# Eight tiles of w_down copied to fp16 in DRAM during the first down pass and loaded from there in the second

**Profile.** How to read it: one execution, slowest core, us unless ns; L and a number is a source line. 1 busy time by engine, 2 the same in 40 slices (tenths; PEclk the granted TensorE clock), 3 DMA queues, 4 the chain that set the end, 5 groups by cost and what they waited for, 6 DMA issues and landing times.

```text
span 3077.0 us, 41184 instructions; the slowest of 8 cores (3026.2 to 3077.0 us)
## 1 busy us (share of the span) xinstructions
PE 2944.9 (96%) x14114; PEld 1380.8 (45%) x14244; DVE 1467.7 (48%) x2154; ACT 1021.4 (33%) x1791; POOL 124.5 (4%) x239
## 2 busy tenths in 40 slices
PE   5999999999798999999999999999999999699997
PEld 2445544444344544444444444444444444244446
DVE  6414122744663122533676545333336677565647
ACT  2212244133332343034665555555411112111133
POOL 0000000000000000000000000000000000000000
PEclk9789999999899999999999999999999999899998
DMA  7546766667885656434998676666756675995674
GB/s 167 100 71 91 119 104 131 147 141 176 188 193 93 113 96 151 83 79 87 206 214 177 126 177 143 127 134 132 172 96 133 137 164 110 182 203 106 138 153 164
DMA packets 187162, 424.99 MB, mean 138 GB/s; under 512 B 19408, under 2 KB 113872, under 8 KB 157008
## 3 DMA queue, kind: packets, MB, share of 16 engines
q0 software_dynamic: 33840, 245.91, 47.6%
q1 hardware_dynamic: 116256, 142.89, 15.6%
q10 hardware_dynamic: 36864, 33.57, 3.2%
HBM read 588.47 MB, written 71.30 MB: 214 GB/s over the span
## 4 chain that ended last, share of the span: by engine, by line
PE 86%; DMA 6%; DVE 3%; issue 2%; SPq 2%; ACT 1%; DVEq 0%; ACTq 0%; POOL 0%; POOLq 0%
PE pb L525 42%; PE pb L329 35%; PE pb L606 3%; PE pb L534 2%; PE pb L378 2%; DMA out<-rowH 2%; DMA rowH<-h_keep 1%; DMA slot<-w_in 1%; SPq L1587 1%; DMA rowX<-x 1%; PE pb L341 1%; DMA f<-x 1%; DVE pt L943 1%; DMA pB<-pBp 0%; PE pb L356 0%
## 5 line engine op out<-in xcount | busy, mean ns | idle before, releaser
L329 PE MATMUL pb<-u,slot 128*128 128x512 bf16 x4311 | 978.4, 387 | 14.9 <-ACT gsa L678 7.5
L329 PEld LDWEIGHTS pb<-u,slot 128*128 128x128 bf16 x4416 | 437.6, 99 | 547.2 <-issue 93.6
L525 PE MATMUL pb<-rawH,wslot 128*128 128x512 f16 x1952 | 445.6, 381 | 3.2 <-ACT qp L819 3.1
L819 ACT ACTIVATE qp<-pb 128x512 f32<-128x512 f32 x342 | 202.8, 593 | 670.7 <-PE pb L525 657.9
L525 PE MATMUL pb<-rawU,wslot 128*128 128x512 f16 x1696 | 384.2, 379 | 0.1
L943 DVE TENSOR_TENSOR qp<-qp,pb 128x512 f32<-128x512 f32 x192 | 131.9, 687 | 385.7 <-ACT qp L819 239.6
L525 PEld LDWEIGHTS pb<-rawH,wslot 128*128 128x128 f16 x1952 | 191.7, 98 | 238.4 <-issue 12.9
L525 PEld LDWEIGHTS pb<-rawU,wslot 128*128 128x128 f16 x1696 | 165.8, 98 | 200.4 <-issue 0.5
L829 ACT ACTIVATE qp<-qp 128x512 f32<-128x512 f32 x192 | 121.0, 630 | 209.2 <-DVE qp L943 181.7
L525 PE MATMUL pb<-S4a,wslot 128*128 128x512 f16 x656 | 162.6, 393 | 27.2 <-DVE f L943 27.2
L525 PE MATMUL pb<-S2a,wslot 128*128 128x512 f16 x656 | 155.9, 381 | 6.1 <-ACT qp L819 4.4
(11 more groups left out here) (173 smaller groups left out, 2803.9 us busy)
## 6 DMA issues: line engine op xcount, KB each, us to landing
wslot<-w_up POOLq DMA_DIRECT2D x64, 1024.0 KB, 9.1
slot<-w_in POOLq DMA_DIRECT2D x56, 1024.0 KB, 12.3
wslot<-w_dn POOLq DMA_DIRECT2D x56, 1024.0 KB, 9.4
hid_keep<-st ACTq DMA_DIRECT2D x256, 128.0 KB, 6.0
slot<-w_cv POOLq DMA_DIRECT2D x18, 1024.0 KB, 10.0
slot<-w_o POOLq DMA_DIRECT2D x16, 1024.0 KB, 8.6
rowX<-x SPq DMA_DIRECT2D x64, 256.0 KB, 8.3
h_keep<-f SPq DMA_DIRECT2D x16, 1024.0 KB, 12.9
```

What stands on the lines that cost most here:

```text
L329: inst = e.matmul(bk, lhsT=w[:, k * n + c0:k * n + c0 + 128], rhs=rhs(k), start=(k == 0), stop=(k == nk - 1))
L525: inst = e.matmul(bk, lhsT=wslots[n % 3][:, blk, k, :], rhs=rhs[:, k, :], start=(start and k == 0), stop=(k == 7), skip_group_check=not start)
L819: e.activation(out=qp[at % 6], in_=banks[3 * (n % 2) + src], func=AF.Copy).then_inc(act_done, T.up("act", "r%d" % (i + 1), n))
```

**Timings so far.**

| | before |
|---|---|
| time, median of 3 | 3049.06 us (3042.49 to 3325.72) |
| the profiled execution's span, slowest core | 3077.0 us (cores 3026.2 to 3077.0) |
| PE busy | 2944.9 us (96%) |
| DVE busy | 1467.7 us (48%) |
| ACT busy | 1021.4 us (33%) |
| DMA queue q0 (GpSimd's, software) | 245.91 MB, 47.6% of 16 engines' span |
| DMA queue q1 (hardware) | 142.89 MB, 15.6% |
| chain of waits by engine | PE 86%, DMA 6%, DVE 3%, issue 2%, SPq 2% |
| loads of w_down into `wslot` | 56 of 1024 KB, 9.4 us from issue to landing |

**Task.**

```python
u = rms_norm(h, g_pre_mlp[l])
f = jnp.square(jax.nn.relu(u @ w_up[l])) @ w_down[l]
h = h + rms_norm(f, g_post_mlp[l])
```

**Change tried.** In the first down pass, behind the loads of quads 66, 69, ..., 87, GpSimd's queue also gets a copy from DRAM to DRAM of one tile of w_down (tiles 0 to 7), cast from float32 to fp16. Quads 96 to 103, the first octet of the second down pass, load their tiles from that copy; the load of quad 96 waits until all eight copies have landed.

```diff
+    w_dn16_d = nc.dram_tensor("w_dn16", [8, 128, 4096], FP16, kind="Internal").ap()
...
     def quad_src(n):
         kind, s, q, t = quad(n)
+        if kind == "dn" and s == LAST and q == 0:
+            return w_dn16_d[t]
         return (w_up_d if kind == "up" else w_dn_d)[8 * q + t]
...
+        dn16_kept = semaphore("dn16_kept")
...
                     e.wait_ge(mm_done, T.at("mm", "W", n - 3))
+                if n == 96:
+                    e.wait_ge(dn16_kept, 128)
                 e.dma_start(out=wslots[n % 3][:, 0:4, :, :].rearrange("p b k c -> p (b k c)"),
                             in_=quad_src(n)).then_inc(w_in[n % 3], 16)
+                if 66 <= n < 90 and n % 3 == 0:
+                    e.dma_start(out=w_dn16_d[(n - 66) // 3], in_=w_dn_d[(n - 66) // 3]).then_inc(dn16_kept, 16)
```

More of the change, by code:

```diff
@@ L221, in slot_of @@
         return (i + SHIFT) % 4
+    LAST = NPASS - 1
     NUP, NQ = 64, 120
@@ L254, in build_program @@
     HQ_AT = [0, 0, 0, 0, 1, 2, 4, 5, 6, 7, 9, 10, 12, 14, 15, 17, 18, 19, 20, 21, 23, 24, 25, 26, 27, 28, 29, 30, 32]
-    LAST = NPASS - 1
     def tail_chunk(r):
```

**Effect.** Faster: a run takes 0.62% less time than it did.

| | before | after |
|---|---|---|
| time, median | 3069.18 us (3042.49 to 3325.72, 4 runs) | 3026.66 us (3025.82 to 3031.03, 4 runs) |
| ratio after to before | | 0.9938, 95% interval 0.9921 to 0.9955 |
| profiled execution's span, slowest core | 3077.0 us (core 6) | 3024.3 us (core 0) |
| cores of it | 3026.2 to 3077.0 | 3001.6 to 3024.3 |
| octet of quads 96 to 103, median of eight cores | 128.0 us (123.1 to 146.4) | 109.8 us (109.6 to 110.7) |

The kernel became 0.6% faster: 19 us of about 3046 (14 to 24 us by the interval). The two medians lie further apart than that because disturbed runs of the kernel before stand among its four; the ratio leaves them out. The 19 us rest on few executions of the kernel before.

What follows compares the result with a forecast made beforehand. The prediction took TensorE to bound nearly all down passes, except quads 96 to 103, held by row stores, reloads and VectorE with DMA 90% busy. From 3049 us it took some 18 us, copies free at PE: 3031 us, between 3008 and 3050.

Steps and rivals of the forecast that it cites:

- the first 48 us of the trouble: Start of octet 96 to 103: first row stores queue behind the 4 MB hidden load; only two or three weight loads.
- the other side: First down pass: a 35 us cast copy makes next load 8 us late eight times, 3095 us; over 2% slower: 0.03.

**Why the prediction was right about the place, met the size by luck, and was wrong about the way.**

**The main cause of the measured outcome.** During quads 96 to 103 the finished rows of pass 0 leave through seven buffers, each stored and then reloaded, four rows for each quad. Before the change a store took 11.1 us and a reload 8.9 us to land (medians over the cores), because 2 MB for each quad were read and cast beside them; VectorE waited for rows, TensorE for VectorE, 8.9 to 27.2 us on each core, and the longer stalls brought back the low clock for some matmuls. With half the bytes a load takes 3.7 us of the 16 DMA engines in place of 6.6, the store and the reload land in 7.1 and 6.5 us, the rows keep pace, and the octet falls from 128.0 to 109.8 us. Seven buffers at four rows for each quad of 12 us give a buffer some 21 us for its round (an estimate); store and reload alone took 20.0 us of that before and take 13.6 now. This is shown: with the copies made but the loads left at float32 the gain was gone (ratio 0.9992, octet 132.4 us); with the same loads from a float32 copy there was none either (1.0071); and with fp16 loads plus 0.5 MB a quad of idle copying, 14.0 of the 18.2 us were lost again (octet 123.8 us). Whether the rows wait for the DMA engines or for the DRAM behind them is not shown.

**Where the time is lost.** The prediction placed the whole gain in the octet of quads 96 to 103 and its chain of row stores and reloads. Right.

**How much is lost there.** The prediction took 147 us against 99 and so 48 us from the slowest core of the profile. The other seven cores took 123 to 132 us; the median loss was 29 us, of which 11 are not the rows' and stayed (below). One core's row was taken for the kernel.

**What a lighter load saves.** The prediction priced an uncast load at 3.5 us of engine time and the casting one at 7.4, 20 to 31 us for the octet. Measured in the medians, for the changed loads issued in the octet: 3.7 and 6.6 us. So the uncast price was right, and the 7.4 us was again the slowest core's. It also multiplied by eight; only six of the lighter loads, those of quads 98 to 103, are issued in the octet, for those of 96 and 97 are issued before it and those of 104 and 105 cast as before. The queue's time over the octet fell by 17.6 us (eight loads of 6.3 us to eight of 4.1).

**What comes back.** "Not all comes back: the first 48 us of the trouble (the first stores, queued behind the 4 MB hidden load) see only two or three weight loads". From this the prediction counted 0.6 to 0.8 of the freed engine time as gain. This is the step that failed. Nearly everything that the rows cost came back: the octet gave 18.2 us for 17.6 us of freed engine time, and PE's wait on the rows is 0 within the octet and 0 to 3.3 us just behind it. That few weight loads fall into the first 48 us is right, they are two; but the hidden load beside them was not what set the length: cut from 4 MB to 0.5 MB in the kernel before, it left the time as it was (ratio 0.9999). And the first half does profit: against 132.4 us with the copies made and unused, the octet lost 7.1 us with only quads 96 to 99 on fp16, and 16.9 with only 100 to 103. The factor of 0.6 to 0.8 had no ground. That the 18 us that came out of it meet the measured 19 us (14 to 24) is luck: a freed engine time that was too large (20 to 31 us) was multiplied by a share that was too small. DMA time was also the wrong currency: the small hidden load took about 13 us of engine time from the octet (63.8 to 50.6 us of the hardware queue) and shortened it by 1.8 us, and the idle copying brought back half of the engine time that the change had freed, and three quarters of the loss. What sets the length is whether a buffer's way round keeps pace with the quads.

**What the copies cost.** The prediction took 6 to 10 us of the engines for each copy and nothing at PE. Right: the queue's share in the first down pass rose from about 48% to 64.9% of 394 us, some 8 us a copy with what the loads beside it slowed down, the octets from quad 72 on stayed at 98.4 to 98.8 us, and the copies alone cost nothing measurable. The price was paid by transfers with time to spare: hidden loads landed in 35.2 us where such loads took 16.5 us, weight loads in 12.2 and not 7.8 us. The margin is thin: with float32 copies, 23.5 us to landing in place of 18.5, weight loads came late and the kernel was 0.7% slower. That is the other side as the prediction described it, the next load late behind a slow copy, at a smaller size than its 35 us a copy.

**What is left of the octet.** 109.8 us is still 11 above the other octets. After the change the chain of waits runs there through the norm at the octet's start: on core 0 from 2581.18 to 2604.19 us it alternates between VectorE, ScalarE and issue, with PE idle 4.4 us on ScalarE and 1.6 + 1.2 us beside it, 1.7 us more in the slow matmuls behind, and 1.8 us for four matmuls of the norm that other octets do not have: 10.7 us of this core's 10.8. No run here changed that part.

The Trainium skill, page "DMA: Bandwidth & Descriptors", section "Issuing engines are not separate DMA queues", says that transfers issued by the sync, scalar and gpsimd engines run on the same 16 DMA engines and interleave; its section "Queues, rings and completion order" adds that an engine takes turns between queues by packets. The runs agree with the first: rows on SyncE's queue went from 13.6 to 18.7 us a way round when 0.5 MB a quad was added to GpSimd's queue. The turn-taking itself is shown by no run here.

**What to carry to other kernels.**

A load that is itself always early can be worth making lighter, if a ring of buffers with a store and a reload in its way round shares the DMA engines with it: look for the transfer whose landing ends the waits, and at what runs beside it. Judge such a ring by its way round against the time of a step, step by step, not by the sum of DMA time over the stretch. Count the loads of a stretch by when they are issued, not by the step that uses them, and read the loss from all cores before pricing it. Moving the cast into an earlier stretch cost nothing here as long as the load behind it in the same queue still landed in time, which is checked at the copy's landing time and not at its share of the engines.

**What the runs showed of the hardware beyond expectation.**

- Engine time as a queue's share is not a fixed price of its bytes: the same eight casting loads (quads 98 to 105, before) took 5.9 to 7.2 us each on different cores of one execution, most on the core with the longest octet (146.4 us) and least on those with the next two longest (131.5 and 130.7 us).
- Idle time of TensorE and slow matmuls behind it do not go together one to one. In the kernel before eight matmuls behind an idle 2.20 us took 3.50 us (core 2, at 2689.59 us) in place of 1.89; in the kernel with fp16 for quads 100 to 103 they took 3.04 us behind 3.39 us and 1.89 us behind 3.15 us, both on core 5.
- Within the kernel after, the same kind of transfer shows both speeds: on core 0 the stores of rows issued while uncast weight loads ran beside them landed in 4.8 to 9.2 us, and those issued from the casting load of quad 104 on, 91 us into the octet, in 10.8 to 13.0 us, but for the last one (5.3 us).
- A DRAM-to-DRAM copy that cast a 2 MB tile to 1 MB landed in 18.5 us (median, beside the other traffic) and took about 8 us of the 16 engines, more than the 5.9 us of the same cast into SBUF (47.8% of 395 us over 32 loads, before); the 8 us hold what the loads beside the copy slowed down, and no run measured the copy by itself.
